# Fifth modulation vector's rows added in the attention by VectorE and GpSimd; the scan's loads issued as buffers come free

## The diff under test

The 16 rows of vector 4 are made in the attention in place of the scan. Their second halves go to VectorE behind the rows of vectors 2 and 3, so that it adds 80 half rows in place of 64, sixteen in each of the pairs 0 to 4. Their first halves go to GpSimd, one behind each of sixteen split pieces, in two of the query weights' buffers. Two more sums over the partitions follow on PE (16 matmuls each); that of vector 3 moves ahead into pair 4. The scan keeps the 16 rows of vector 5, four each for pairs 1 to 4, in a ring of two buffers. The scan's loads are put into another order in SyncE's queue: the last solve's gather goes ahead of the blocks of pair 2, rows and vectors are issued two at a time between the other loads, and ten pieces of the output weights have their place ahead of the last rows' end. In the scan one copy goes from ScalarE to VectorE.

```diff
-ROWS_HALF, ROWS_EACH = 2 * 2 * KT, (16, 16, 12, 12, 8, 0)
+ROWS_HALF, ROWS_EACH = 5 * KT, (16, 16, 16, 16, 16, 0)
-ROWS_WHOLE, RINGW = 2 * KT, 8
+ROWS_WHOLE, RINGW = KT, 2
-ROW_AFTER_FIRST = (14, 15, 16, 17)
+POOL_ROWS, RINGP = KT, 2
-FIRST_SLOTS = (0, 11, 12, 13, *range(1, 11), RING2)
+FIRST_SLOTS = (0, *range(ROWS_FROM + RINGW, RING2), *range(ROWS_FROM, ROWS_FROM + RINGW), 1, 2, RING2)
+BESIDE_ROWS, UNSHARED = RING2 - 2 - RINGW, RING2 - 2
...
+        pool_rring, pool_sum = qring[:RINGP], take(PIECE, F32, early)
...
             elif slot1(n) >= RING1:
                 there(eng, ("q",))
                 eng.wait_ge(used_dve, ROWS_HALF)
+                eng.wait_ge(pool_rows, 2 * POOL_ROWS)
...
+        def pool_row(eng, k):
+
+            if k >= RINGP:
+                eng.wait_ge(pool_rows, 2 * (k - RINGP) + 2)
+            else:
+                there(eng, ("q",))
+            eng.dma_start(pool_rring[k % RINGP], adarows[2 * KT + k, :, 0:PIECE]).then_inc(pool_rowld[k % RINGP], 16)
...
                 piece(n)
+                if n - PLACE["t", 3, 0] < POOL_ROWS:
+                    pool_row(sp, n - PLACE["t", 3, 0])
...
                 if j + 1 == BPAIRS:
                     load_vectors(2)
-                    load_keys(2)
-                    sp.wait_ge(F["stored"], 16 * 4 * BPAIRS)
-                    there(sp, ("lw", j, 1))
-                    for i in range(8):
+                    for i in range(RINGW):
                         whole_row(sp, i)
-                    load_blocks(2)
-                    load_late(1)
+                    load_keys(2)
                 gather(j)
...
+                if j + 1 == BPAIRS:
+                    load_blocks(2)
+                    load_late(1)
+                    for i in range(RINGW, 4):
+                        whole_row(sp, i)
+                    load_vectors(3)
+                    for i in range(4, 4 + RINGW):
+                        whole_row(sp, i)
+                    load_turned_blocks(2)
+                    piece2(0)
...
+            load_keys(3)
+            for j in range(2, BPAIRS - 1):
+                load_blocks(j + 1)
+                load_late(j)
+                for i in range(4 * j - 4 + RINGW, 4 * j):
+                    whole_row(sp, i)
+                if j + 2 < BPAIRS:
+                    load_vectors(j + 2)
+                for i in range(4 * j, min(4 * j + RINGW, ROWS_WHOLE)):
+                    whole_row(sp, i)
+                if j == 3:
+                    for n in range(5, BESIDE_ROWS):
+                        piece2(n)
+                load_turned_blocks(j + 1)
+                if j == 2:
+                    scatter(last)
+                    features_stored(sp)
+                if j + 2 < BPAIRS:
+                    load_keys(j + 2)
+                if j == 2:
+                    for n in range(1, 5):
+                        piece2(n)
...
+                k = n - PLACE["t", 3, 0]
+                if 0 <= k < POOL_ROWS:
+                    row, scale = pool_rring[k % RINGP], csil[:, k, 0:1].to_broadcast([P, PIECE])
+                    pool.wait_ge(pool_rowld[k % RINGP], 16 * (QUERIES // RINGQ + k // RINGP) + 16)
+                    if k == 0:
+                        pool.wait_ge(silu, 2)
+                        G.tensor_tensor(pool_sum, row, scale, ALU.mult).then_inc(pool_rows, 2)
+                    else:
+                        G.tensor_tensor(row, row, scale, ALU.mult).then_inc(pool_rows, 1)
+                        pool.wait_ge(pool_rows, 2 * k + 1)
+                        G.tensor_tensor(pool_sum, pool_sum, row, ALU.add).then_inc(pool_rows, 1)
...
             for j in range(BPAIRS):
-                rows = 8 * j - 8 if 1 <= j <= ROWS_WHOLE // 8 else None
+                rows = 4 * j - 4 if 1 <= j <= ROWS_WHOLE // 4 else None
...
-            S_.copy(chunked(BT)[HD:], stacked(stack_bk)[0:HD, :, 1, :]).then_inc(R["second_heads"], 1)
+            V.tensor_copy(chunked(BT)[HD:], stacked(stack_bk)[0:HD, :, 1, :]).then_inc(R["second_heads"], 1)
```

More of the change, by code:

```diff
@@ L204, in bank_uses @@
             add(("vT", j, g), 6 + g, "s")
+        if j == 4:
+            add(("ms", 3), 5, "v")
         for g in range(2):
             add(("sc", j, g), 4 + g, "v")
+        if j == 4:
+            add(("mq",), 5, "v")
         for g in range(2):
@@ L217, in bank_uses @@
     add(("mix",), 5, "v")
-    add(("ms", 3), 6, "v")
+    add(("ms", 4), 6, "v")
     for n in range(LORA, NTILES):
@@ L251, in bank_uses @@
                 chain(j - 1, *CHAIN[n - CHAIN_FROM])
-        if 1 <= j <= ROWS_WHOLE // 8:
-            rows(2 * j - 2)
+        if 1 <= j <= ROWS_WHOLE // 4:
+            rows(j - 1)
         for g in range(3):
@@ L262, in bank_uses @@
                 add(("mean", j - 1), 6, "v")
-        if 1 <= j <= ROWS_WHOLE // 8:
-            rows(2 * j - 1)
         for g in range(3):
@@ L490, in build_block @@
         loaded0 = [sem(f"modulation_tile_{b}_loaded") for b in range(RING0)]
-        used_pe, used_dve = sem("modulation_tiles_used"), sem("modulation_rows_added")
+        used_pe, used_dve = sem("modulation_tiles_then_query_weights_used"), sem("modulation_rows_added")
         rowld = [sem(f"modulation_rows_{b}_loaded") for b in range(RINGR)]
         rows_copied, rows_turned = sem("modulation_rows_copied"), sem("modulation_rows_on_partitions")
-        query_loaded, queries_used = [sem(f"query_weights_{b}_loaded") for b in range(RINGQ)], sem("query_weights_used")
+        pool_rowld, pool_rows = [sem(f"slot_{b}_of_queries_then_pool_rows_loaded") for b in range(RINGP)], sem("modulation_rows_by_pool")
+        query_loaded = pool_rowld + [sem(f"query_weights_{b}_loaded") for b in range(RINGP, RINGQ)]
         rawld = [sem(f"raw_slot_{b}_loaded") for b in range(RING1 + RINGX)]
@@ L637, in build_block, with half_row_at @@
         block = es.enter_context(nc.Block())
+        def half_row_at(i):
+            return (i // (2 * KT), i // 2 % KT, i % 2) if i < 4 * KT else (2, i - 4 * KT, 1)
         def half_row(eng, i):
@@ L678, in query_piece @@
                 if m >= RINGQ:
-                    sp.wait_ge(queries_used, 2 * ((m - RINGQ) // 2) + 2)
+                    sp.wait_ge(used_pe, 2 * KT + 2 * ((m - RINGQ) // 2) + 2)
                 elif m >= RINGQ_EARLY:
@@ L780, in load_turned_blocks @@
                     backward_blocks(j, q, XT, xtimg, R["turned_blocks"])
[L782 to L788, removed]
-                    load_keys(2)
-                    sp.wait_ge(F["stored"], 16 * 4 * BPAIRS)
-                    there(sp, ("lw", j, 1))
-                    for i in range(8):
-                        whole_row(sp, i)
-                    load_blocks(2)
-                    load_late(1)
[L796 to L815, removed]
             last = BPAIRS - 1
@@ L835, in piece2 @@
                     sp.dma_start(to, (w_out if kind == "out" else w_down)[row]).then_inc(rawld2[slot], 16)
[L837 to L844, removed]
-                        whole_row(sp, i)
[L846 to L853, removed]
-                        piece2(n)
[L855 to L860, removed]
-                        piece2(n)
+            for n in range(FIRST_LORA + RING1, FIRST_LORA + 12):
+                piece(n)
@@ new lines, in _ @@
+            for j in range(BPAIRS):
+                for n in range(FIRST_LORA + 12 + 4 * j, min(FIRST_LORA + 16 + 4 * j, N1)):
+                    piece(n)
+                if j + 1 == BPAIRS:
+                    load_vectors(2)
+                    for i in range(RINGW):
+                        whole_row(sp, i)
+                    load_keys(2)
+                if j + 2 == BPAIRS:
+                    sp.wait_ge(used1, N1)
+                    load_keys(0)
+                    sp.dma_start(masks, small_masks).then_inc(R["masks"], 16)
+                gather(j)
+                if j + 3 == BPAIRS:
+                    load_vectors(0)
+                    load_blocks(0)
+                if j + 2 == BPAIRS:
+                    load_turned_blocks(0)
+                    load_vectors(1)
+                    load_keys(1)
+                    load_blocks(1)
+                    load_late(0)
+                    load_turned_blocks(1)
+                if j + 1 == BPAIRS:
+                    load_blocks(2)
[7 more added lines that the diff above has]
+                    piece2(0)
+                if j:
+                    scatter(j - 1)
+                solve(j)
@@ L862, in _ @@
+            sp.wait_ge(R["rows"], ROWS_WHOLE)
+            there(sp, ("bk", last - 1, 4))
+            there(sp, ("at", last - 1, 2))
+            ready(sp, ("rr", last - 1, 0))
+            for n in range(BESIDE_ROWS, RING2):
+                piece2(n)
             load_late(last)
@@ L970, in queries @@
                     else:
-                        mm.then_inc(queries_used, 2)
+                        mm.then_inc(used_pe, 2)
                     yield
@@ L1005, in finish, with summed, pool_modulation @@
                     pass
```

(77 more changed lines are left out.)

5 lines of the change are left out of this document (2 added, 3 removed).

## What the kernel has to compute

```python
def modulation(cvec, w_ada, b_ada):
    m = jnp.matmul(jax.nn.silu(cvec), w_ada) + b_ada      # w_ada: 2048 x (6 x 2048), float32
    return jnp.split(m[..., None, :], N_MOD, axis=-1)

sh1, sc1, g1, sh2, sc2, g2 = modulation(c, ada_w[l], ada_b[l])
zl = jnp.matmul(xl * (1.0 + sc1) + sh1, w_in[l])
ya_l = chunk_gmlp(...)           # mixer A
yb_l, yb_c = rwkv_mixer(...)     # mixer B: a scan in two directions, 6 pairs of heads
yc_l, yc_c = na_mixer(...)       # mixer C: attention, 6 pairs of heads
mix_l = jnp.matmul(jnp.concatenate([ya_l, yb_l, yc_l], axis=-1), w_out[l])
xl = layer_norm(ALPHA * xl + g1 * mix_l, ln1_g[l], ln1_b[l])
xl = layer_norm(ALPHA * xl + g2 * sq_relu_mlp(xl * (1.0 + sc2) + sh2, w_up[l], w_down[l]), ln2_g[l], ln2_b[l])
```

## Baseline

| | before |
|---|---|
| median of 3 runs | 1474.8 us |
| the profiled execution's own time | 1475.02 us |
| its span, slowest core (core 5) | 1472.9 us |
| spans of the 8 cores | 1456.6 to 1472.9 us |
| granted TensorE clock, mean of core 5 | 0.934 |
| PE, VectorE, ScalarE, GpSimd busy | 1220.2, 595.7, 292.2, 364.6 us |
| DMA moved, over the span | 357.51 MB, 243 GB/s |
| chain that ended last | PE 42%, DMA 32%, GpSimd 12%, SyncE's queue 5% |

### One profiled run, no edit

How to read it: one execution, slowest core, us unless ns; L and a number is a source line. 1 busy time by engine, 2 the same in 40 slices (tenths; PEclk the granted TensorE clock), 3 DMA queues, 4 the chain that set the end, 5 groups by cost and what they waited for, 6 DMA issues and landing times.

```text
span 1472.9 us, 25418 instructions; the slowest of 8 cores (1456.6 to 1472.9 us)
## 1 busy us (share of the span) xinstructions
PE 1220.2 (83%) x10946; PEld 853.0 (58%) x10946; DVE 595.7 (40%) x1044; ACT 292.2 (20%) x540; POOL 364.6 (25%) x436
## 2 busy tenths in 40 slices
PE   3577988999979999999887789689977986776765
PEld 0144777999858998888776577467542332221211
DVE  0222386765366466788678434343342000000002
ACT  0111201111350143323334133133110000000000
POOL 1000052343006103967858557000000000000000
PEclk9777999999999999999998799798997999999999
DMA  9989688865672114351535877888999999999995
GB/s 287 319 274 325 241 252 259 266 210 183 201 254 84 58 51 137 126 167 33 184 112 189 260 219 235 267 293 272 335 334 346 339 341 338 337 343 335 339 338 227
DMA packets 103814, 357.51 MB, mean 243 GB/s; under 512 B 42680, under 2 KB 46288, under 8 KB 75544
## 3 DMA queue, kind: packets, MB, share of 16 engines
q1 hardware_dynamic: 87528, 296.95, 61.3%
q10 hardware_dynamic: 16176, 58.95, 12.4%
HBM read 333.80 MB, written 22.05 MB: 242 GB/s over the span
## 4 chain that ended last, share of the span: by engine, by line
PE 42%; DMA 32%; POOL 12%; SPq 5%; DVE 4%; issue 3%; ACT 1%; ACTq 0%; DVEq 0%; POOLq 0%
DMA buf<-w_up 9%; DMA buf<-w_down 9%; PE bank L1352 7%; DMA buf<-ada 7%; PE bank L939 7%; PE bank L940 6%; PE bank L941 6%; POOL buf L911 6%; POOL buf L910 6%; PE bank L1190 2%; DMA buf<-diagonal_blocks 2%; SPq L759 2%; PE bank L1057 1%; DMA turned_inverse_blocks<-buf 1%; PE bank L1224 1%
## 5 line engine op out<-in xcount | busy, mean ns | idle before, releaser
L1352 PE MATMUL bank<-buf 128*64 128x512 f32 x1152 | 275.9, 609 | 87.5 <-DMA buf<-w_down 43.0
L939 PE MATMUL bank<-buf 128*128 128x330 f32 (+1 forms) x832 | 296.6, 356 | 5.9 <-POOL buf L890 3.1
L940 PE MATMUL bank<-buf 128*128 128x330 f32 (+1 forms) x832 | 290.7, 349 | 0.0
L941 PE MATMUL bank<-buf 128*128 128x330 f32 (+1 forms) x832 | 290.3, 349 | 0.0
L1352 PEld LDWEIGHTS bank<-buf 128*64 128x64 f32 x1152 | 76.5, 138 | 262.5 <-issue 109.4
L939 PEld LDWEIGHTS bank<-buf 128*128 128x128 f32 x832 | 161.5, 194 | 28.9 <-issue 13.4
L941 PEld LDWEIGHTS bank<-buf 128*128 128x128 f32 x832 | 161.3, 194 | 9.2
L940 PEld LDWEIGHTS bank<-buf 128*128 128x128 f32 x832 | 161.9, 195 | 7.5
L888 POOL CAST buf<-buf 128x1024 fp32r<-128x1024 f32 x30 | 35.9, 1198 | 372.5 <-DMA buf<-wst 372.5
L911 POOL TENSOR_TENSOR buf<-buf 68x30 f32<-68x30 f32 (+9 forms) x180 | 123.1, 684 | 14.1
L910 POOL TENSOR_TENSOR buf<-buf 68x30 f32<-68x30 f32 (+9 forms) x180 | 113.2, 629 | 14.1
(11 more groups left out here) (249 smaller groups left out, 1366.1 us busy)
## 6 DMA issues: line engine op xcount, KB each, us to landing
buf<-w_up SPq DMA_DIRECT2D x64, 1024.0 KB, 32.5
buf<-w_down SPq DMA_DIRECT2D x64, 1024.0 KB, 33.1
buf<-ada SPq DMA_DIRECT2D x32, 1024.0 KB, 10.6
buf<-adaquarters SPq DMA_DIRECT2D x32, 1024.0 KB, 18.1
buf<-adarows ACTq DMA_DIRECT2D x60, 512.0 KB, 6.2
buf<-wst SPq DMA_DIRECT2D x52, 512.0 KB, 5.4
buf<-w_out SPq DMA_DIRECT2D x16, 1024.0 KB, 23.8
buf<-wvu SPq DMA_DIRECT2D x16, 512.0 KB, 6.1
```

Source lines behind the costliest of these rows:

```text
L939: pe.matmul(dst, wh[slot][:, c], high, start=k == 0, stop=False)
L940: pe.matmul(dst, wh[slot][:, c], rest, start=False, stop=False)
L941: mm = pe.matmul(dst, wl[slot][:, c], high, start=False, stop=k == KT - 1)
L1352: mm = pe.matmul(dst[hs, :], lhs, piece[:, columns(b, h)], start=first, stop=last_one)
```

## Timing with the edit

Change in run time: +3.9%.

The change makes the kernel slower: 1533.45 us (1528.36 to 1538.38 in 4 runs) against 1474.97 us, a ratio of 1.0386 with a 95% interval of 1.0336 to 1.0436. The profiled execution took 1538.38 us with a span of 1536.6 us.

The account below looks back on a forecast made before the run. PE was taken to pace the attention, PE with DMA nearly as busy the scan, and DMA the end. Gains of 24 + 12 + 5 less 5 us gave 36 us, so 1474.8 became about 1439 us, range 1410 to 1463.

Parts of the forecast that it names:

- "Both fit into idle time", 5 us in all: Attention: the added VectorE and GpSimd additions fit into idle time up to 500 us; 5 us allowed in all.
- "about 2 us": Attention: PE gets half as many one-column sums again, costing about 2 us.
- VectorE's additions at 1.70 us: Attention: sixteen half-row additions more on VectorE at 1.70 us each, 27 us.
- GpSimd's two passes at 2.65 us: Attention: sixteen half-row additions on GpSimd, each two passes of 2.65 us, an estimated 85 us.
- The way to a slower kernel: Attention: mutual slowing brings split pieces late to PE, 3.3 us each, 53 us; about 1492 us; slower at 0.07.
- 24 us of PE work taken from the scan: Scan: sixteen of thirty-two row pieces and their turning leave PE, half of 39.0 and 8.4 us, gaining 24 us.
- 12 us of row waits that should go: Scan: of 14.3 us of waits ahead of row pieces, 12 us go, as fewer loads share the queue.
- The last solve's gather issued sooner, 5 us: Scan: the gather issued ahead of the blocks and most rows may spare PE some 5 us of pauses.
- The end on DMA follows the scan: Output weights and MLP: DMA could give back 51 us, but the full fourteen-slot ring limits the gain to the scan's.
- the scan's half of the estimate: Scan: gains of 24 us of PE work, 12 us of row waits and 5 us of pauses.

## Review

### Why the prediction was wrong

The forecast was 1439 us, 36 us faster; the kernel took 1533 us, 58 us slower. The main cause is VectorE in the attention. The change gives it sixteen more half-row additions, and GpSimd's added passes slow its additions: 162 us of them in place of 101 us in the traces. Its queue also holds the softmax steps that PE needs, pair by pair, so the stage became 49.6 us longer (the first step behind it starts at 619.9 in place of 570.3 us).

- **"Both fit into idle time", 5 us in all.** This is the step that failed: the prediction allowed 5 us for all of the row work in the attention, which became 49.6 us longer. The step set 27 us of VectorE and 85 us of GpSimd against idle times of 57 and 100 us in a stretch of 140 us. Its "about 2 us" for PE's added one-column sums was small as well (5.3 us measured). Idle time over a stretch is not room in each turn of the loop. A pair took PE 39 us. At the 1.7 us of before, sixteen additions are 27 us of a pair; at the 2.2 us of after they are 35 us, and with the softmax steps and the waits for rows VectorE's turn was 46 to 57 us on the slowest core. The trace of before already had the warning: the pairs with sixteen additions took 42.3 and 41.9 us, those with twelve or fewer 38.9 us. PE, which was said to set the pace, was idle for 53.1 us up to the first solve in place of 20.9, and busy for 15.6 us more.
- **VectorE's additions at 1.70 us.** The figure is a mean over two speeds: before, 38 of 60 additions ran with GpSimd at rest and took 1.28 us, 22 ran beside it and took 2.49 us. With GpSimd's sixteen rows beside them they took 2.19 us; with GpSimd's arithmetic left out 1.5 us, and the stage came back by 28.9 us, the kernel to 1508 us. With VectorE's sixteen additions left out and the sum of vector 3 back behind the attention, the stage came back by 21 us and the kernel to 1515 us. With both parts undone the first solve started at 570.5 us, as before. So over half of the attention's loss comes from GpSimd's row arithmetic, which slows VectorE. The Trainium skill, SBUF — State Buffer, "SBUF: two separate sides", says that a VectorE instruction with two inputs in SBUF and a GpSimd instruction that reads SBUF share one pair of ports, which whichever starts first holds for its whole length. The 1.28 us of an addition beside a resting GpSimd and the 2.8 us beside a busy one agree with such sharing; that the ports are held to an instruction's end no run here shows by itself.
- **GpSimd's two passes at 2.65 us.** Right in size: 2.5 and 3.1 us were measured. The price was paid on VectorE.
- **The way to a slower kernel.** The prediction named a mutual slowing, but through split pieces that reach PE late. That wait rose only from 3.1 to 4.2 us. PE waited for the rows behind the one-column sums and, by way of ScalarE's copies, for VectorE: ScalarE's queue stood until VectorE's additions had freed the row buffers. ScalarE's queue mostly passed the delay on: with all of its row loads left out the kernel still took 1525 us, the stage came back by only 8.8 us, and PE waited for VectorE directly, 22.7 us for added rows and 17.6 us for a copy that VectorE's queue holds behind the additions.
- **24 us of PE work taken from the scan.** The work did go, and was worth almost nothing. With sixteen rows fewer and all else as before the kernel took 1474.7 us, 0.9965 of before (0.9926 to 1.0004), and the scan was 2.7 us shorter. The row products stood in pauses: in that kernel PE was busy for 20.5 us less between the first solve and the output weights and idle for 14.8 us more, its waits for ScalarE's copies rose from 8.6 to 24.5 us, and pair 3 still waited for rows issued behind GpSimd's last solve, which started at 873.2 us in place of 874.5.
- **12 us of row waits that should go.** The waits rose from 14.3 to 32.2 us. A ring of two lets a row load start only when a product two rows earlier is done; with the ring of two and the attention as before, SyncE's queue stood 12.3 us in four such waits. With a ring of eight in the new order, and three pieces of the output weights beside it in place of ten, the scan was 15.8 us shorter, and the kernel, with the attention as before, took 1469 us in place of 1485 to 1487 us.
- **The last solve's gather issued sooner, 5 us.** Not seen: from the first to the last solve it took 304.2 us before and 311.4 us after. It was longer still in both kernels with the new order and the attention as before, 312.5 us with the ring of two and 314.1 with the ring of eight, and with the latter the scan was 446.2 us long, 3.9 us shorter than before. So the start of the last solve did not set the scan's length there. Why the new order delays it was not looked into.
- **The end on DMA follows the scan.** This held: from the first product of the output weights to the last product of the MLP it took 432.0 us before and 429.1 after, though 16.8 MB had left the scan and ten pieces had a place earlier.

Had only the scan's half of the estimate been made well, the forecast would have been "hardly a gain to be had": even with vector 4's rows gone for nothing, 1469 us was the best that any of these kernels showed. Of the 21 us that VectorE's part cost, the share of the sixteen additions and that of the sum of vector 3, which the change moved into pair 4, were not measured apart; PE stood 8.1 us ahead of the sum of vector 2 and 6.0 us ahead of that of vector 3.

### What to carry to other kernels

Before work is moved onto an engine that looks idle, price one turn of the loop that it serves: its work per turn, at the speed it has when its new neighbours run, against the turn of the engine that sets the pace. Ask the same of the place the work leaves: if its instructions stand where the pace-setter waits for something else, taking them away gives back only a longer wait, and a run that leaves them out shows it before anything is moved. When a ring is cut to save space, count the waits that its loads bring into the queue they are issued from.

### What the runs showed of the hardware

Two float32 streams on VectorE and GpSimd slow each other, both ways. A 128x1024 addition on VectorE took 1.28 us beside a resting GpSimd and 2.8 us beside one that ran pass after pass, up to 3.4 us. Single casts of the same size on GpSimd went from 1.04 to 2.03 us and single subtractions from 2.40 to 3.19 us; the medians of thirty went from 1.04 to 1.52 us and from 2.40 to 2.44 us, as GpSimd often ran without an addition beside it. The two costs of the attention, 28.9 us by GpSimd and 21.2 us by VectorE's further additions, summed to what leaving out both gave back, 49.4 us.
